# POOL subtracts each weight slot's low part in four quarters, with one signal

### What is the reference?

```python
xn = rmsnorm(x, g_mix)
u_lru, y_lru, q, k, v, gates = jnp.split(xn @ w_in, IN_SPLITS, axis=-1)
...
x = x + (g[:, :, 0] * br_lru + g[:, :, 1] * br_attn) @ w_out
gate_pre, up = jnp.split(rmsnorm(x, g_ffn) @ w_up, [D_FF], axis=-1)
...
x = x + (jax.nn.gelu(gc) * up) @ w_down
```

### Which lines change?

The one instruction that writes the low part of a slot becomes four, each over 256 columns. Only the last of the four raises the semaphore. The two low parts that are written outside of this helper (lines 448 and 452) stay as they are.

```diff
                     pool.wait_ge(w_hi_done, p * 2 + (s + 1))
-                    nc.gpsimd.tensor_tensor(w_lo[s][:, :], w_raw[s][:, :], w_hi[s][:, :].bitcast(F32), ALU.subtract).then_inc(ready, 1)
+                    for q in range(4):
+                        part = slice(q * DM // 4, (q + 1) * DM // 4)
+                        last = nc.gpsimd.tensor_tensor(w_lo[s][:, part], w_raw[s][:, part], w_hi[s][:, part].bitcast(F32), ALU.subtract)
+                    last.then_inc(ready, 1)
```

### Where does the old version spend its time?

One profiled execution on the slowest core, in us unless ns is written; L12 is line 12 of the kernel. 1 busy time (PEld: TensorE's weight loads), 2 busy tenths in 40 slices (PEclk: granted clock), 3 DMA queues, 4 the chain that ended last, 5 costly groups with the idle time before them and its releaser, 6 DMA issues.

```text
span 1790.5 us, 29794 instructions
## 1 busy us (share of the span) xinstructions
PE 1778.1 (99%) x11192; PEld 1723.6 (96%) x11192; DVE 838.1 (47%) x1626; ACT 560.8 (31%) x1120; POOL 496.1 (28%) x280
## 2 busy tenths in 40 slices
PE   9999999999999999999999999999999999999999
PEld 8998877899999998999999999999999999999999
DVE  7967667411266674113464555312555511555511
ACT  5636444300277674112132333101233200333300
POOL 1221111232232332332233322333332233333222
PEclk9999999999999999999999999999999999999999
DMA  4011010111111111111311111111111111111113
GB/s 164 31 46 32 25 35 25 36 51 47 48 42 38 53 41 36 47 47 47 144 42 41 47 47 47 39 44 48 47 47 47 47 42 40 47 47 47 47 47 122
DMA packets 33090, 90.15 MB, mean 50 GB/s; under 512 B 7536, under 2 KB 12944, under 8 KB 33040
## 3 DMA queue, kind: packets, MB, share of 16 engines
q1 hardware_dynamic: 29632, 83.32, 14.1%
q10 hardware_dynamic: 3408, 6.11, 1.0%
HBM read 83.70 MB, written 4.73 MB: 49 GB/s over the span
## 4 chain that ended last, share of the span: by engine, by line
PE 96%; DVE 2%; ACT 1%; DMA 0%; issue 0%; SPq 0%; ACTq 0%; DVEq 0%
PE banks L467 87%; PE banks L619 2%; PE banks L549 2%; PE banks L582 1%; PE banks L605 1%; PE banks L799 1%; PE banks L798 1%; PE banks L559 1%; DVE x_lo L1283 1%; DMA resid<-xT 0%; DVE resid L1276 0%; ACT pr L994 0%; DVE pr L1396 0%; DVE merged L1291 0%; DVE FA L1534 0%
## 5 line engine op out<-in xcount | busy, mean ns | idle before, releaser
L467 PE MATMUL banks<-x_hi,w_hi 128*128 128x352 f32 x1752 | 578.1, 330 | 1.9 <-DVE x_lo L1268 1.9
L467 PE MATMUL banks<-x_hi,w_lo 128*128 128x352 f32 x1752 | 567.1, 324 | 0.0
L467 PE MATMUL banks<-x_lo,w_hi 128*128 128x352 f32 x1752 | 565.1, 323 | 0.0
L437 POOL TENSOR_SCALAR w_hi<-w_raw 128x1024 fp32r<-128x1024 f32 x136 | 154.1, 1133 | 1241.6 <-DMA w_raw<-W 1241.6
L467 PE MATMUL banks<-h_hi,w_lo 128*128 128x352 f32 x1152 | 372.7, 323 | 0.0
L467 PE MATMUL banks<-h_hi,w_hi 128*128 128x352 f32 x1152 | 372.4, 323 | 0.0
L467 PE MATMUL banks<-h_lo,w_hi 128*128 128x352 f32 x1152 | 371.6, 323 | 0.0
L467 PEld LDWEIGHTS banks<-x_hi,w_hi 128*128 128x128 f32 x1752 | 330.0, 188 | 6.8 <-DVE x_lo L1268 1.5
L439 POOL TENSOR_TENSOR w_lo<-w_raw,w_hi 128x1024 fp32r<-128x1024 f32 x136 | 332.5, 2445 | 11.3
L467 PEld LDWEIGHTS banks<-x_lo,w_hi 128*128 128x128 f32 x1752 | 329.6, 188 | 3.0
L467 PEld LDWEIGHTS banks<-x_hi,w_lo 128*128 128x128 f32 x1752 | 329.0, 188 | 0.0
(11 more groups left out here) (211 smaller groups left out, 1837.7 us busy)
## 6 DMA issues: line engine op xcount, KB each, us to landing
w_raw<-W SPq DMA_DIRECT2D x137, 512.0 KB, 3.4
sqsum<-xT ACTq DMA_DIRECT2D x2, 2112.0 KB, 12.5
o_yT<-resid SPq DMA_DIRECT2D x7, 528.0 KB, 5.3
resid<-xT SPq DMA_DIRECT2D x4, 704.0 KB, 9.9
resid<-xT SPq DMA_DIRECT2D x4, 352.0 KB, 5.8
w_raw<-W SPq DMA_DIRECT2D x4, 256.0 KB, 5.3
wabs<-wab ACTq DMA_DIRECT2D x8, 128.0 KB, 2.0
o_yT<-resid SPq DMA_DIRECT2D x3, 176.0 KB, 1.8
```

Source lines behind the costliest of these rows:

```text
L437: nc.gpsimd.tensor_scalar(w_hi[s][:, :], w_raw[s][:, :], 1.0, 0.0, ALU.mult, ALU.add).then_inc(w_hi_done, 1)
L467: last = nc.tensor.matmul(out[:, 0:cn], w[s if wt is None else wt][:, k * P:(k + 1) * P], x[:, k, cc:cc + cn], start=(k == 0 and j == 0), ...
```

### How fast was the old version?

| | before |
|---|---|
| device time, median of 3 runs | 1793.32 us (1791.23 to 1793.38) |
| the profiled execution: its time, its span | 1792.54 us, 1790.5 us |
| TensorE matmuls busy | 1778.1 us (99% of the span) |
| VectorE, ScalarE, POOL busy | 838.1, 560.8, 496.1 us |
| chain that ended last, by engine | TensorE 96%, VectorE 2%, ScalarE 1% |
| TensorE's waits, all that are listed | 9.5 us, none of them for weights |
| POOL, low part of a slot (line 439) | 136 instructions, 332.5 us, mean 2445 ns |
| POOL, high part of a slot (line 437) | 136 instructions, 154.1 us, mean 1133 ns |
| weight load of 512 KB, issue to landing | 3.4 us |

### What did the forecast say?

The prediction took TensorE to bound the kernel and POOL's some 40 us of added work to fall in idle time and slack, adding zero on the path: 1793.3 us, range 1790.8 to 1796.0.

### Did it help?

The kernel needs nearly the same time, 0.18% less.

| | before | after |
|---|---|---|
| device time, median of 12 runs each | 1792.26 us | 1789.40 us (1787.80 to 1792.93) |
| ratio after / before, 95% interval | | 0.9982 (0.9975 to 0.9989) |
| the profiled execution: its time, its span | | 1790.24 us, 1788.2 us |
| POOL busy, instructions | 496.1 us, 280 | 593.3 us, 688 |
| VectorE busy | 838.1 us | 820.3 us |

A forecast was written before the change was run, and what follows sets the result against it.

The forecast's parts named there:

- TensorE bounds the kernel: Whole kernel: TensorE is busy for 1778.1 of 1790.5 us, and the chain that ended last lies on it for 96%.
- The low parts are off the path: POOL's low parts of weights: TensorE's waits name none for weights, so only their lateness matters; nothing comes earlier.
- The first low part took 3.04 us against 2.40: First loop-free slot: its low part is held up while VectorE works; each quarter might be held up anew by 0.64 us.
- Each added instruction costs 0.1 us: POOL's low part: three more instructions add 0.3 us to a slot, 2.4 growing to 2.7, some 40 us over 136 slots.
- The steady slack of 4.8 us: Steady stage: slots follow every 11.70 us and take 6.9, leaving about 4.8 us, enough even for 2 to 2.5 us more.
- The two tight early slots: Slots ready at 32.43 and 120.92 us have 1.1 and 1.0 us left, three times the 0.3 us expected.
- the worst case: Strongest way to end slower: quarters held up anew make both tight early slots 1 to 1.5 us late, about 1796 us.
- The sum on the path is zero: Whole kernel: the added POOL work costs TensorE's path nothing, so the time stays 1793.3 us.
- within 0.2%: Whole kernel's time: no change beyond 0.2%, chance 0.92; faster by over 0.2% had 0.02, slower 0.06.

### Why was the prediction wrong?

The main cause: while a POOL instruction runs, many of VectorE's instructions cannot, and in a few places TensorE waits for just these. An addition of 128x4 elements on VectorE, 0.16 us by itself, took 2.36 us beside a whole low part and ended with it to 0.02 us. Beside halves it took 1.13 us, beside quarters 0.70, each time ending with the piece that was running. With quarters in only the 16 slots of the attention stage the kernel took 0.9984 of its time (0.9975 to 0.9993), as with quarters everywhere (0.9982); with quarters in only the 118 slots after it, or in only the first two, 1.0002.

This agrees with the Trainium skill, "SBUF — State Buffer", section "SBUF: two separate sides": VectorE and GpSimd (POOL) share one pair of ports as an exclusive lock, and whichever starts first has it for the whole instruction. The cases that the page names, a VectorE instruction with two SBUF inputs and one in a 2-port mode, fit the additions and may fit the scalings of pr that were held up here; the trace shows only how long they took and not which port they used.

Point by point:

- *TensorE bounds the kernel.* Right: it is busy for 1777.0 of 1788.2 us after.
- *The low parts are off the path, so the only question is how much later they may come; with the signal on the last quarter nothing comes earlier.* This is the step that failed. It asked what waits for POOL's result and not what waits for POOL to be done, and so put at nothing what POOL's long instruction costs VectorE. In the profile before, TensorE waited 1.4 and 0.5 us for VectorE's pr in the attention stage and 1.3 us for the norm factors at the start, all behind VectorE instructions held up by POOL. After, 0.8 us of these 3.2 is left. The list of waits names VectorE for the first two and "issue" for the third; for none of the three does it name POOL.
- *The first low part took 3.04 us against 2.40, so VectorE sometimes holds up POOL.* Right, and read in one direction only: in the same microseconds an addition of VectorE took 2.60 us in place of 0.53.
- *Each added instruction costs 0.1 us, 0.3 us for a slot.* Too low: 0.42 us for an undisturbed slot (2.82 against 2.40), and 0.70 on average (3.15 against 2.45), 95 us more for all 136 slots where 40 were forecast.
- *The steady slack of 4.8 us swallows that.* Right in the profile of the change, where TensorE's only wait for a low part came at the first slot. It failed at one slot elsewhere: with quarters in only the 118 late slots, and with quarters in every slot but two of the attention stage, the low part near 838 us took 6.0 us in place of 2.55 and TensorE waited 0.5 us for it.
- *The two tight early slots come in time; in the worst case each is 1 to 1.5 us late.* The first came 1.25 us later than before, as in the worst case, with VectorE now taking turns between its quarters, but that cost only 0.47 us; the second was in time.
- *The sum on the path is zero.* It is about -3 us (1792.26 to 1789.40 us), below the range's end of 1790.8 us. The change of 0.18% is still one of "within 0.2%", to which the prediction gave 0.92, but that is no merit of its mechanism, which had nothing that could make the kernel faster. Of the 3.9 us between the forecast of 1793.3 us and the measured time, 1.0 us is the time of before, which was 1793.3 us in three runs and 1792.26 in twelve. In the profiles 0.99 us came at the start and in the first attention blocks, 0.90 us in the rest of the attention stage, none later.

What stays open is how the gain is shared among the attention slots. With quarters in only the two slots that POOL makes near 241 and 252 us, one profile gained 2.0 us there, but the median of 11 runs gained nothing. A possible reason, not tested, is which of two instructions comes first. An addition of VectorE issued 0.01 us behind POOL's high part, which stays whole, took 1.05 us, and one issued just ahead of it 0.16. In the profiles both orders occur. With the addition behind, TensorE's wait was 1.4 or 1.1 us with the low part whole and 0.8 with quarters; with the addition ahead it was 1.1 us and none.

### What carries over to other kernels?

When two engines can hold each other up, an instruction that nobody waits for can still be on the path: look for short instructions of VectorE with long records, and compare their ends with those of POOL's. Cutting a long POOL instruction into pieces lets VectorE in between; it pays only where a third engine waits for what VectorE was about to make, and it costs POOL time (0.42 us for an undisturbed slot here, 3.5 us for one that VectorE got in between) that a tight slot may not have. The share of busy time doesn't show such places: 118 slots that freed VectorE brought nothing, 16 brought as much as all.

### What did the hardware show besides?

TensorE's granted clock drops for some 3 us in places that differ from one execution to the next, and each drop costs about 1.5 us, half as much as the change is worth. In the execution with quarters in the first two slots alone it fell at the start, after TensorE had waited 1.74 us for x_lo, long before POOL's first slot (stretch, its length, each engine's busy time, then the granted clock, DMA share, GB/s):

```profile
9.00:11.00 2.00, 1.58 (x6) 1.32 (x6) 2.00 (x5) 2.00 (x5) 0.00 (x0) 0.71 1.05 397
11.00:13.00 2.00, 2.00 (x7) 1.92 (x7) 2.00 (x5) 2.00 (x5) 0.00 (x0) 0.50 1.07 388
```

0.50 is the lower of its two levels, 1.2 GHz. In the execution of the kernel before it was near 700 us, after a wait of 2.40 us for d_lo:

```profile
700.00:710.00 10.00, 10.00 (x55) 10.00 (x54) 3.15 (x7) 2.83 (x4) 0.20 (x1) 0.84 0.15 54
```

With quarters in the attention stage, the same wait of 2.41 us was not followed by a drop:

```profile
700.00:710.00 10.00, 10.00 (x64) 10.00 (x63) 1.57 (x3) 1.79 (x4) 3.46 (x2) 1.00 0.19 52
```

That is the step of about 1.5 us by which some profiles gained on that of before between 640 and 721 us, and a reason why one profile says little about a change of this size. Runs of one batch compared at equal mean granted clock (median us, number of runs in brackets) show the same order:

| quarters in | at 1.000 | before, at 1.000 | at 0.999 | before, at 0.999 |
|---|---|---|---|---|
| the attention stage, 16 slots | 1789.54 (6) | 1791.66 (7) | 1791.12 (5) | 1792.91 (22) |
| the 118 slots after it | 1792.63 (3) | 1791.66 (7) | 1792.99 (6) | 1792.91 (22) |
| the first two slots | 1792.48 (1) | 1791.66 (7) | 1791.98 (6) | 1792.91 (22) |
| two attention slots, near 241 and 252 us | none | 1791.27 (6) | 1792.24 (8) | 1793.07 (10) |

The attention stage gains 1.8 to 2.1 us at either clock, and the late slots show no gain. The last two rows lean to a gain of some 0.8 us at 0.999 that their medians hid, but so few runs do not show it. For the change itself the medians are 1788.95 us at 1.000 (5 runs) and 1789.70 at 0.999 (6 runs); in the batches of the experiments the kernel before took 1791.42 us (13 runs) and 1793.05 us (32 runs) at these clocks.
